# Scores on halves of the rows with chunks in pairs, a first expert that starts early, and an unrolled last stage, in one encoder layer

## The diff under test

In `differential` a chunk's scores are six matmuls of 64 contracted rows: for each part product, one on rows 0 to 63 (first map) and one on rows 64 to 127 (second map). The keys are stored once, loaded by one transfer and split once per head; the queries' high and low parts are tiles of their own. TensorE's order goes in pairs of chunks: scores of two, turns of two, value products of two. `route` loads the first expert's first three weight chunks and gathers its rows. The last expert's part also loads and splits the weights of the last stage (with the gain of its norm multiplied in), and its last products are ordered by output half, each half scaled and added by itself. `gated_ple` is unrolled, has no weights of its own to load, keeps four tiles of `pp` instead of two, and turns tile n+1 ahead of tile n's products.

```diff
 # differential
-        k_hi = [m.sb(f"k_hi{i}", [P, 2, SEQ], F32R) for i in range(2)]
-        k_lo = [m.sb(f"k_lo{i}", [P, 2, SEQ], F32R) for i in range(2)]
+        k_hi = [m.sb(f"k_hi{i}", [P, SEQ], F32R) for i in range(2)]
+        k_lo = [m.sb(f"k_lo{i}", [P, SEQ], F32R) for i in range(2)]
...
-            def load_k(h, c):
-                for half in range(2):
-                    sp.dma_start(k_st[half * DH:(half + 1) * DH, :], k_dram[h, c]).then_inc(k_loaded, 16)
+            def load_k(h):
+                sp.dma_start(k_st[:, :], k_dram[h]).then_inc(k_loaded, 16)
...
-                    for half in range(2):
-                        sp.dma_start(q_raw[b][half * DH:(half + 1) * DH, :, :], q_dram[h, :, :, bass.ds(i * P, P)]
-                                     ).then_inc(q_loaded[b], 16)
+                    sp.dma_start(q_raw[b][:, :], q_dram[h, :, bass.ds(i * P, P)]).then_inc(q_loaded[b], 16)
...
                     if at(i, 0) and h < DIFF_HEADS - 1:
-                        sp.wait_ge(k_lo_ready, 2 * h + 2)
-                        load_k(h + 1, 0)
+                        sp.wait_ge(k_lo_ready, h + 1)
+                        load_k(h + 1)
                     if at(i, 3) and h < DIFF_HEADS - 1:
-                        if h == 0:
-                            sp.wait_ge(k_lo_ready, 2)
-                        else:
+                        if h >= 1:
                             sp.wait_ge(pv_groups, h * QB * CH)
                         load_v(h + 1)
-                    if at(i, 3) and h < DIFF_HEADS - 1:
-                        sp.wait_ge(k_lo_ready, 2 * h + 3)
-                        load_k(h + 1, 1)
...
-                pool.tensor_tensor(q_parts[b][:, :, :], q_raw[b][:, :, :], q_high[b][:, :, :],
+                pool.tensor_tensor(q_lo[b][:, :], q_raw[b][:, :], q_hi[b][:, :].bitcast(F32),
                                    ALU.subtract).then_inc(q_ready, 1)
...
-                if h < DIFF_HEADS - 1 and (at(i, 1) or at(i, 3)):
-                    if h >= 1 and at(i, 1):
+                if h < DIFF_HEADS - 1 and at(i, 2):
+                    if h >= 1:
                         act.wait_ge(s_ready, h * QB * 8)
-                    split_k(h + 1, i // 2)
+                    split_k(h + 1)
...
             def scores(n, b, h, g):
-                for c in range(2):
-                    u = n * 8 + (2 * g + c)
...
-                    if not isinstance(n, int) or u >= 4:
-                        pe.wait_ge(biased, u - 3)
-                    rows = slice(g * BANK, (g + 1) * BANK)
-                    pe.matmul(s_ps[:, 2 * (g % 2) + c, :], q_parts[b][:, c, :], k_hi[h % 2][:, c, rows],
-                              start=True, stop=False)
-                    pe.matmul(s_ps[:, 2 * (g % 2) + c, :], q_parts[b][:, c, :], k_lo[h % 2][:, c, rows],
-                              start=False, stop=True).then_inc(s_ready, 1)
+                u = n * 8 + 2 * g
+                if not isinstance(n, int) or u >= 4:
+                    pe.wait_ge(biased, u - 2)
+                keys = slice(g * BANK, (g + 1) * BANK)
+                for of_q, of_k in ((q_hi, k_hi), (q_hi, k_lo), (q_lo, k_hi)):
+                    for c in range(2):
+                        rows = slice(c * DH, (c + 1) * DH)
+                        mm = pe.matmul(s_ps[:, 2 * (g % 2) + c, :], of_q[b][rows, :], of_k[h % 2][rows, keys],
+                                       start=(of_k is k_hi and of_q is q_hi), stop=(of_q is q_lo))
+                        if of_q is q_lo:
+                            mm.then_inc(s_ready, 1)
...
             def step(n, b, h, i):
                 for g in range(CH):
-                    if has(n, i, 0):
+                    if has(n, i, 0) and g % 2 == 0:
                         scores(n, b, h, g)
+                        scores(n, b, h, g + 1)
+                    if g % 2:
+                        continue
                     if has(n, i, 2):
                         turn(n, b, g)
+                        turn(n, b, g + 1)
                     if g == 0 and has(n, i, 3):
                         values(n, b, 3, head_of(n, h, i, 3), CH - 1)
-                    if g >= 1 and has(n, i, 2):
-                        values(n, b, 2, head_of(n, h, i, 2), g - 1)
+                    if g == 2 and has(n, i, 2):
+                        values(n, b, 2, head_of(n, h, i, 2), 1)
+                    if has(n, i, 2):
+                        values(n, b, 2, head_of(n, h, i, 2), g)
 # route
+            for c in range(EXP_RING):
+                sp.dma_start(wide(first.w_st[c]), gate_up_chunk(w_gate, w_up, 0, c)).then_inc(first.w_loaded[c], 16)
...
+            pool.wait_ge(tokens_made, 1)
+            gather_rows(pool, first, slot_token, hn_moe, 0, ticks)
+            pool.wait_ge(first.gathered, 32)
 # experts, on SyncE, ScalarE and VectorE of the last expert
+                    if is_last(e) and c < KB:
+                        if c >= 2:
+                            sp.wait_ge(pwlo_ready, c - 1)
+                        sp.dma_start(pw_st[c % 2][:, :], w_ple_gate[0, c * P:(c + 1) * P, :]).then_inc(pw_loaded[c % 2], 16)
...
+                act.activation(pw[0][:, k, :], pw_st[k % 2][:, :], ACT.Copy, scale=pgain[:, k:k + 1]).then_inc(pwhi_ready, 1)
...
+                dve.scalar_tensor_tensor(out=pw[1][:, k, :], in0=pw_st[k % 2][:, :], scalar=pgain[:, k:k + 1],
+                                         in1=pw[0][:, k, :].bitcast(F32), op0=ALU.mult, op1=ALU.subtract).then_inc(pwlo_ready, 1)
 # experts, on TensorE
+                if is_last(e) and q == NC - 1:
+                    for a in range(HALVES):
+                        for f in range(FB):
+                            mm = product(f, a)
+                        mm.then_inc(y_half, 1)
+                    return
 # gated_ple, on TensorE
-            run(pe, step)
+            turn(0)
+            for n in range(TILES):
+                if n + 1 < TILES:
+                    turn(n + 1)
+                products(n)
```

More of the change, by code:

```diff
@@ L1551, in _, with __init__, gate_up_chunk, wide @@
             run(pe, step)
-def route(nc, logits, slot_token, slot_gate, p_emb, w_ple_proj, pp):
+EXP_CH = 2 * P
+EXP_RING = 3
+class FirstExpert:
+    def __init__(self, m):
+        self.w_st = [m.sb(f"w_st{r}", [P, KB * EXP_CH]) for r in range(EXP_RING)]
+        self.rows = m.sb("rows", [P, CAP // P, D])
+        self.tokens = m.sb("tokens", [P, CAP // P], U32)
+        self.w_loaded = [m.sem(f"w_loaded{r}") for r in range(EXP_RING)]
+        self.tokens_ready = m.sem("tokens_ready")
+        self.gathered = m.sem("gathered")
+def gate_up_chunk(w_gate, w_up, e, c):
+    q, kind = c // 2, c % 2
+    return (w_gate, w_up)[kind][0].rearrange("e (k p) c -> e p k c", p=P)[
+        bass.ds(e, 1), :, :, q * EXP_CH:(q + 1) * EXP_CH].rearrange("e p k c -> (e p) k c")
+def wide(t):
+    return t[:, :].rearrange("p (k c) -> p k c", c=EXP_CH)
+def gather_rows(pool, first, slot_token, hn_moe, e, ticks):
+    pool.tensor_copy(first.tokens[:, :], slot_token[:, :, bass.ds(e, 1)].rearrange("p a e -> p (a e)")
+                     ).then_inc(first.tokens_ready, 1)
+    pool.wait_ge(first.tokens_ready, e + 1)
+    pool.sem_inc(ticks, 1)
+    for a in range(CAP // P):
+        pool.indirect_dma_start(out=first.rows[:, a, :], out_offset=None, in_=hn_moe,
+                                in_offset=bass.IndirectOffsetOnAxis(ap=first.tokens[:, a:a + 1], axis=0)
+                                ).then_inc(first.gathered, 16)
+def route(nc, logits, slot_token, slot_gate, p_emb, w_ple_proj, pp, hn_moe, w_gate, w_up, first):
     TE = TILES * E
@@ L1944, in experts @@
         ident = m.sb("ident", [P, P])
-        w_st = [m.sb(f"w_st{r}", [P, KB * CH]) for r in range(RING)]
+        w_st, w_loaded, rows, gathered = first.w_st, first.w_loaded, first.rows, first.gathered
+        pw_st = [m.sb(f"pw_st{b}", [P, D]) for b in range(2)]
+        pgain = m.sb("pgain", [P, KB])
         w_hi = [m.sb(f"w_hi{r}", [P, KB * CH], F32R) for r in range(RING)]
         w_lo = [m.sb(f"w_lo{r}", [P, KB * CH], F32R) for r in range(RING)]
-        tokens = m.sb("tokens", [P, HALVES], U32)
         tokens_out = m.sb("tokens_out", [P, HALVES], U32)
-        rows = m.sb("rows", [P, HALVES, D])
         xt_hi = m.sb("xt_hi", [P, KB, CAP], F32R)
@@ L1990, in expert @@
                     r = c % RING
[L1991 to L1998, removed]
+                    if isinstance(e, int) and e == 0 and c < RING:
+                        continue
+                    sp.wait_ge(wlo_ready, e * PER + (c - RING + 1))
+                    if c < 2 * NC:
+                        src, dst = gate_up_chunk(w_gate, w_up, e, c), wide(w_st[r])
                     else:
+                        q = c - 2 * NC
                         src = w_down[0].rearrange("e (k p) c -> e p k c", p=P)[
@@ L2010, in _ @@
             credit(pool, y_free, 1)
-            def gather(e):
```

(156 more changed lines are left out.)

283 lines of the change are left out of this document (115 added, 168 removed).

## What the kernel has to compute

```python
def differential_attention(q, k, v, lam, slopes):
    # q, k: (B, S, H, 2, dh) (q pre-scaled); v: (B, S, H, 2*dh)
    def block(args):
        q_i, i = args                                   # 128 queries
        s = jnp.einsum('bqhcd,bkhcd->bhcqk', q_i, k).astype(jnp.float32)
        s = s - slopes[:, None, None, None] * dist
        pr = jax.nn.softmax(s, axis=-1)
        a = pr[:, :, 0] - lam * pr[:, :, 1]
        return jnp.einsum('bhqk,bkhe->bqhe', a.astype(v.dtype), v)

def expert_choice_moe(x, w_router, w_gate, w_up, w_down):
    aff = jax.nn.softmax((x @ w_router).astype(jnp.float32), axis=-1)
    g, idx = lax.top_k(aff.transpose(0, 2, 1), cap)
    xs = jax.vmap(lambda xb, ib: xb[ib])(x, idx)
    hid = jax.nn.silu(jnp.einsum('becd,edf->becf', xs, w_gate)) * jnp.einsum('becd,edf->becf', xs, w_up)
    y = jnp.einsum('becf,efd->becd', hid, w_down) * g[..., None].astype(x.dtype)
    return ...                                          # y added to the rows of its tokens

h = h + jnp.concatenate([o_na, o_df], axis=-1) @ w_out[i]
h = h + expert_choice_moe(rmsnorm(h, g_moe[i]), ...)
h = h + jax.nn.sigmoid(rmsnorm(h, g_ple[i]) @ w_ple_gate[i]) * (p[i] @ w_ple_proj[i])
return rmsnorm(h, g_final)
```

## The kernel as it stood

| | |
|---|---|
| time, median of 3 runs | 3401.84 us (3400.95 to 3403.12) |
| the profiled execution, its own time | 3409.17 us |
| its span in the profile | 3407.5 us |
| TensorE matmuls busy | 3078.2 us (90% of the span) |
| VectorE, ScalarE, GpSimd busy | 1663.5, 1376.0, 948.0 us |
| mean granted TensorE clock | 0.952 of full speed |
| first to last score matmul of `differential` | 925.2 to 1543.4 us |
| first load of `experts`, first load of `gated_ple` | 1984.88, 3148.59 us |

### Its profile

How to read it: one execution, slowest core, us unless ns; L and a number is a source line. 1 busy time by engine, 2 the same in 40 slices (tenths; PEclk the granted TensorE clock), 3 DMA queues, 4 the chain that set the end, 5 groups by cost and what they waited for, 6 DMA issues and landing times. The chain is left out here.

```text
span 3407.5 us, 55949 instructions
## 1 busy us (share of the span) xinstructions
PE 3078.2 (90%) x19125; PEld 2705.3 (79%) x19125; DVE 1663.5 (49%) x3015; ACT 1376.0 (40%) x1945; POOL 948.0 (28%) x1024
## 2 busy tenths in 40 slices
PE   7999997799689999995998679999999999997787
PEld 5888886688578888884777579899998999996576
DVE  5111110566477676774443745555555555553444
ACT  4000000577477667773222334434344343432332
POOL 1311100455277777773211400011000110000000
PEclk9999999899799999997999889999999999998899
DMA  4222212434344453442333356667666676664432
GB/s 145 81 71 75 74 59 64 135 112 128 103 144 149 137 162 124 135 142 104 134 120 110 106 186 198 216 203 222 208 197 209 200 225 203 202 204 118 148 111 93
DMA packets 305457, 490.61 MB, mean 144 GB/s; under 512 B 40894, under 2 KB 235454, under 8 KB 294590
## 3 DMA queue, kind: packets, MB, share of 16 engines
q1 hardware_dynamic: 286910, 451.34, 40.1%
q0 software_dynamic: 9216, 33.56, 4.2%
q10 hardware_dynamic: 9216, 4.20, 0.4%
HBM read 395.00 MB, written 94.04 MB: 144 GB/s over the span
## 5 line engine op out<-in xcount | busy, mean ns | idle before, releaser
L2106 DVE TENSOR_TENSOR ex_w_lo<-ex_w_st,ex_w_hi 128x2048 fp32r<-128x2048 f32 x192 | 440.2, 2293 | 360.7 <-ACT ex_w_hi L2053 360.7
L2196 PE MATMUL ex_gu_ps<-ex_xt_hi,ex_w_hi 128*128 128x256 f32 x2048 | 575.1, 281 | 13.4 <-PE ex_y_ps L2218 11.1
L2198 PE MATMUL ex_gu_ps<-ex_xt_hi,ex_w_lo 128*128 128x256 f32 x2048 | 572.0, 279 | 0.0
L2197 PE MATMUL ex_gu_ps<-ex_xt_lo,ex_w_hi 128*128 128x256 f32 x2048 | 571.7, 279 | 0.0
L2053 ACT ACTIVATE ex_w_hi<-ex_w_st 128x2048 fp32r<-128x2048 f32 x192 | 367.0, 1912 | 330.7 <-PE ex_y_ps L2218 175.7
L2196 PEld LDWEIGHTS ex_gu_ps<-ex_xt_hi,ex_w_hi 128*128 128x128 f32 x2048 | 385.1, 188 | 20.0 <-issue 20.0
L2198 PEld LDWEIGHTS ex_gu_ps<-ex_xt_hi,ex_w_lo 128*128 128x128 f32 x2048 | 385.7, 188 | 0.0
L2197 PEld LDWEIGHTS ex_gu_ps<-ex_xt_lo,ex_w_hi 128*128 128x128 f32 x2048 | 384.0, 188 | 0.0
L362 PE MATMUL pr_out<-pr_h_hi,pr_w_all 128*128 128x512 f32 x1024 | 324.3, 396 | 14.4 <-DVE pr_h_lo L291 8.5
L1141 DVE CUSTOM_DVE_ANT_0 df_probs<-df_s_ps,df_bias,df_nmax 128x512 f32<-128x512 f32 x384 | 272.7, 747 | 131.7 <-PE df_s_ps L1195 78.0
L2037 POOL DMA_INDIRECT h_res<-ex_y,ex_tokens_out x32 | 50.9, 1591 | 992.5 <-DVE ex_y L2132 987.6
(11 more groups left out here) (258 smaller groups left out, 6087.5 us busy)
## 6 DMA issues: line engine op xcount, KB each, us to landing
df_bias<-alibi SPq DMA_DIRECT2D x64, 1024.0 KB, 5.5
ex_w_st<-in_w_gate SPq DMA_DIRECT2D x64, 1024.0 KB, 5.1
ex_w_st<-in_w_up SPq DMA_DIRECT2D x64, 1024.0 KB, 5.2
ex_w_st<-in_w_down SPq DMA_DIRECT2D x64, 1024.0 KB, 4.9
feat_t<-pr_stage SPq DMA_DIRECT2D x64, 256.0 KB, 2.4
pr_wst<-in_w_in SPq DMA_DIRECT2D x12, 1024.0 KB, 6.0
pr_xt<-in_x SPq DMA_DIRECT2D x16, 512.0 KB, 3.9
v_tok<-pr_stage SPq DMA_DIRECT2D x32, 256.0 KB, 2.0
```

The costliest lines, as they stand in the source:

```text
L2106: dve.tensor_tensor(w_lo[r][:, :], w_st[r][:, :], w_hi[r][:, :].bitcast(F32), ALU.subtract).then_inc(wlo_ready, 1)
L2196: pe.matmul(dst, hi[:, k, cols], xt_hi[:, k, :], start=(k == 0), stop=False)
L2197: pe.matmul(dst, hi[:, k, cols], xt_lo[:, k, :], start=False, stop=False)
L2198: mm = pe.matmul(dst, lo[:, k, cols], xt_hi[:, k, :], start=False, stop=(k == KB - 1))
```

## Expected

The prediction took TensorE to bound the attention, busy for all 200 us of a window. Savings of 35 + 25 + 5 + 7 + 30 = 102 us gave 3300 us, range 3255 to 3345.

## Timing with the edit

Faster: a run takes 3.0% less time than it did.

The changed kernel takes 3302.39 us, median of 4 runs (3300.13 to 3305.74), for 3402.48 us of the kernel before beside it. The ratio is 0.9704, with a 95% interval of 0.9687 to 0.972: 3.0% faster.

What follows compares the result with a forecast made beforehand.

Steps and rivals of the forecast that it cites:

- Steady steps of the attention: Differential attention: a step of four chunks takes 8.5 us instead of 9.0, 64 x 0.55 = 35 us saved.
- the halves run side by side: Attention scores: both 64-row matmuls of a pair run in parallel, so six cost three slots, 0.69 us for 0.92.
- the allowance for the change of shape: Attention scores of a chunk: about 0.8 us instead of 0.69, for imperfect overlap and the change of shape.
- Grouping two chunks: TensorE in the attention: pairs remove half of the refills between kinds (0.31 instead of 0.23 us at the first).
- The changes of head: Attention: TensorE loses 8 of 45 us as queries queue behind the second key load; 25 us saved, start included.
- The first load of the attention: Start of the attention: the shorter first load gives 5 us.
- the first expert, forecast 7 us: Start of the experts: the 16.2 us wait for rows is half hidden by earlier load and gather, 7 us.
- The last stage: Last stage: later tiles' waits go, the weights' split moves into the last expert, an extra barrier costs little; 30 us.
- tile n+1 is now turned ahead of tile n's products: Last stage: this new order on TensorE removes the transposes' waiting over the later tiles, 30 of 60.5 us.
- the wait before the first tile stays: Last stage: some 30 of the transposes' 60.5 us of waiting come before the first tile and remain.

## Afterwards

### Why the prediction was right in its sum and wrong in its parts

The time, 3302.4 us, lies beside the forecast 3300 us, and the direction was right. That it lies so near is luck: of the five terms of the sum two held, and the errors of the others cancelled. In the place of 35 + 25 + 5 + 7 + 30 us the traces and runs show about 5 + 33 + 6 + 7 + 46, an estimate from the figures below.

The main cause of the outcome is that two waits for small loads went. In the attention the queries' load stood in SyncE's order behind a second load of the next head's keys and behind SyncE's wait for the split that frees the keys' buffer; in the last stage the load of a tile's rows was issued one tile too late. With a second key load and its wait alone put back, the kernel took 3332.3 us for 3302.4; with the tile's load alone issued one tile later, 3323.1 us. Together they are 50 us of the 100. The 64-row scores matter mostly through the first of these: with them the keys are stored once, and one load a head is enough.

- Steady steps of the attention, forecast 35 us (8.5 us a step for 9.0): this step failed. The two traces show 9.05 and 8.97 us a step, 0.08 us, or 5 us over 64 steps. That the halves run side by side held: a pair takes 0.23 us, the slot of one full matmul. What failed is the allowance for the change of shape, 0.11 us a chunk. With the old scores but the same pairs of chunks, two chunks took 4.51 us, with the 64-row scores 4.39 us where no score waits: two slots are 0.46 us and going to 64 rows and back takes 0.34 of it, 0.17 us a chunk even with half as many changes. The Trainium skill (TensorEngine Tiling, Key Properties) says that a change of the tiling mode drains the engine; the trace agrees, with 0.34 us for there and back. The sum also had no term for a wait for a PSUM bank, once a step, that the pairs bring here: 0.30 us instead of 0.23 to the pair's second chunk's first score and 0.34 for 0.23 to its second, 0.18 us together.
- Grouping two chunks, forecast 0.2 us a step from fewer refills: the size was off, and the reason with it. With scores of 128 rows pairs moved the time from 3350.0 to 3343.1 us, with scores of 64 rows single chunks moved it from 3302.4 to 3335.3 us. A step of 128-row scores went from 9.05 to 9.01 us with pairs, for the 0.2 us forecast. Pairs are worth 33 us with the 64-row scores mostly because they halve the shape changes; with single chunks a chunk of 64-row scores takes 2.37 us, more than the 2.25 us of the kernel before.
- The changes of head, forecast 25 us because the query load queues behind the second key load: the place was right and the mechanism half of it. With a second key load and its wait put back into the changed kernel, the queries' load took no longer than usual, 4.4 us from issue to copy; it came late because SyncE had stood 8 us at the wait for the split ahead of the key load. In the kernel before it was issued late too, behind some 2.3 us of that wait, and took 10.7 us as well.
- The size of that term was larger, about 33 us. Between the first and the last score 47.8 us went in the two traces, but the same attention put back in the changed kernel took 7.6 us less than in the trace before, so 40 us are sure. Less 5 us of the steady steps and 2 us that are only moved to the next stretch it is 33. The second load with its wait cost 27 us (the stretch of scores is 597.3 us with it and 570.1 without). From first score to first score, the three steps in which the queries came late took 17.3, 18.0 and 17.9 us before, at a granted clock of 0.80 or 0.81, and 9.8, 10.0 and 10.1 us after, at 1.00: 23 us. With the load put back they took 19.0, 18.9 and 19.0, so that run overstates a little what they had cost. The rest lies mostly in steps next to them (10.5 to 10.6 us before) and in the first steps of two heads (12.9 and 13.0). The fewer splits of keys (3.4 us each on VectorE before, once a head instead of twice) are a likely cause, which no run measured alone.
- The first load of the attention, forecast 5 us, gave 6.0; the first expert, forecast 7 us, gave 6.6, and its turns wait 7 us for an identity matrix where they waited 16 us for gathered rows. Both terms held.
- The last stage, forecast 30 us, gave 45.8. Two steps failed. I held that tile n+1 is now turned ahead of tile n's products; but TensorE's order was already so, and what changed is that the load of a tile is issued one tile earlier. One tile later, with all else kept, a tile takes 13.4 us instead of 12.0 (before: 13.8). The other 7 of the 28.8 us between the stage's first and last product no run took apart. And I held that the wait before the first tile stays; it went from 29.6 to 21.6 us. From the last product of the experts to the first of the last stage it is 28.9 us for 45.9: the first load comes 4.6 us earlier (15.3 us after the last product for 19.9), which the halves of the last output allow, and from it to the first product it is 13.6 us for 26.0. Most of these 12.4 us are the weights, split ahead of the stage: before, ScalarE split four chunks between the first tile's turns and their copy (6.3 us, now 1.1), and the first product waited 2.9 us for a split. About 3 us more are the first load, whose rows were used 6.5 us after its issue and now 3.7. This is read from the two traces; no run put the splits back.
- No term foresaw 4.1 us gained within the experts and 5.4 us lost between the attention and the route. The first is within what the same experts differed by from trace to trace (1123.2 to 1127.8 us), and some 2 us of the second only follow from the earlier last score; the rest was not followed up.

### What to carry to other kernels

Ask of each small load what stands before it in the order of the engine that issues it, waits for semaphores as well as large transfers, and of each ring of buffers how many steps ahead its load is issued: here a key load, with the wait for its buffer, ahead of 64 KB of queries cost 9 us at each of three changes of head, and one tile of lead 20 us in a stage of 16 tiles. Scores over 64 features can run as two matmuls on two halves of the rows in one slot, but count the changes between that shape and the full one, 0.34 us for there and back here, and group the work so that they are few. When parts of a change are summed, take the program's order for each engine from both versions before an order is named as the gain.

### What was not expected of the hardware

The text on the kernel before says that TensorE executes its instructions in the order in which they are written. By the trace this did not hold between the two halves of the rows. Three matmuls on the first half and then three on the second ran two to a slot, as when they alternate, and the time was the same (3301.9 and 3302.4 us). The Trainium skill (TensorE: Matmul & The Clock Gate, The mechanism) tells of a window in which weight loads for another row group are pulled ahead, and of matmuls that start strictly in the order of the program; the first agrees with this trace, in which the weight loads of the two halves start together as well, and for the second the measurement decides: here matmuls of the second half start beside the first half's matmul of the same part product, ahead of two that were written before them, and it is 0.23 us from pair to pair. The order written is that of the kernel's source; no run here looked at the order of the instructions as they reached the engine.
